# Four conditioning sums of layer 2, moved from the steps of one attention to the steps of the other

### Which function is being tuned?

```python
for l in range(DEPTH):
    mod = (jax.nn.silu(cond) @ P['ada_w'][l] + P['ada_b'][l])[:, None, :]    # 1024 x 6144, for c and for c_ctx
    sh1, sc1, g1, sh2, sc2, g2 = jnp.split(mod, 6, axis=-1)
    h = rms_norm(x, P['norm1_g'][l]) * (1 + sc1) + sh1
    ...   # layer 1: convolution and 8-head attention; layer 2: differential attention, 8 heads x 2 maps
    x = x + g1 * out
    h = rms_norm(x, P['norm2_g'][l]) * (1 + sc2) + sh2
    x = x + g2 * hier_moe(h, P, l)
```

### Which lines change?

Only the sum of part 1 stays in layer 1's attention, at step 2. The sums of parts 2, 3, 4 and 5 are made at steps 2, 7, 12 and 17 of layer 2's attention and turned at steps 5, 10, 15 and 20. Their sixteen pieces of weights move in the ring's order from behind layer 1's key/value weights to behind layer 2's projection weights.

```diff
-        yield pair(0), pair(1), pair(TURN_LAG), pair(OUT_LAG)
+        yield pair(0), pair(1), pair(TURN_LAG), pair(OUT_LAG), DIFF_ADA_AT_STEP.get(s), DIFF_ADA_AT_STEP.get(s - ADA_LAG)
...
-ADA_AT_STEP = {2 + 5 * i: (1, 1 + i) for i in range(5)}
+ADA_AT_STEP = {2: (1, 1)}
+DIFF_ADA_AT_STEP = {2 + 5 * i: (1, 2 + i) for i in range(4)}
...
             if out is not None:
                 g.add(("o", l, out), DIFF_OUT_BY[out % NT])
+            if sums:
+                g.add(("ada",) + sums, "s")
+            if columns:
+                g.add(("adaT",) + columns, "v")
...
             for b in range(12):
                 out.append((("w_qkv", b), ("qkv", b, 2)))
+            for s in sorted(DIFF_ADA_AT_STEP):
+                ada(*DIFF_ADA_AT_STEP[s])
...
 # TensorE, at the end of a step of layer 2's attention
+                    if sums:
+                        ada_sums(*sums)
+                    if columns:
+                        ada_columns(*columns)
...
 # ScalarE, at the end of a step, ahead of the squares of a finished head
+                    if sums:
+                        ada_copy(*sums)
...
 # VectorE, at the end of a step
+                    if columns:
+                        ada_columns(*columns)
```

More of the change, by code:

```diff
@@ L223, in psum_order @@
             g.add(("kT", l, h), "v")
-        for scores, combined, turned, out in diff_steps() if l else ():
+        for scores, combined, turned, out, sums, columns in diff_steps() if l else ():
             if scores is not None:
@@ L868, in diff_attention @@
                 is_read(pe, ("kT", 1, HEADS - 1))
-                for scores, combined, turned, out_of in diff_steps():
+                for scores, combined, turned, out_of, sums, columns in diff_steps():
                     if scores is not None:
```

### What does the profiler show before the change?

One profiled execution on the slowest core, in us unless ns is written; L12 is line 12 of the kernel. 1 busy time (PEld: TensorE's weight loads), 2 busy tenths in 40 slices (PEclk: granted clock), 3 DMA queues, 4 the chain that ended last, 5 costly groups with the idle time before them and its releaser, 6 DMA issues.

```text
span 1119.4 us, 20330 instructions
## 1 busy us (share of the span) xinstructions
PE 958.4 (86%) x7602; PEld 639.0 (57%) x7602; DVE 486.2 (43%) x1245; ACT 333.5 (30%) x849; POOL 137.0 (12%) x193
## 2 busy tenths in 40 slices
PE   5899798999679988887869999887977898888877
PEld 3446655555465554545548888755546554555554
DVE  3069977531453433333340044397135443233325
ACT  3211344450423222222241111387023332222222
POOL 1400140000221100000000050500022100000000
PEclk8999899899879999999989999998987999999999
DMA  9999734692268999999973233300225999999994
GB/s 347 299 317 351 287 118 154 242 354 79 75 272 359 418 416 417 418 418 418 417 265 125 81 108 121 105 1 1 76 75 209 373 418 414 418 418 417 418 418 158
DMA packets 84910, 302.05 MB, mean 270 GB/s; under 512 B 5540, under 2 KB 34448, under 8 KB 68464
## 3 DMA queue, kind: packets, MB, share of 16 engines
q1 hardware_dynamic: 81584, 291.03, 66.8%
q0 software_dynamic: 2832, 8.61, 2.8%
q10 hardware_dynamic: 432, 1.57, 0.3%
HBM read 291.87 MB, written 9.32 MB: 269 GB/s over the span
## 4 chain that ended last, share of the span: by engine, by line
PE 48%; DMA 29%; DVE 16%; issue 3%; ACT 3%; POOL 1%; SPq 1%; DVEq 0%; ACTq 0%; POOLq 0%
DMA ring<-in_moe_w_up_dram 27%; PE banks L691 26%; PE banks L1022 5%; DVE a L1611 5%; PE banks L700 3%; PE banks L1066 3%; PE banks L729 2%; PE banks L1017 2%; DVE a L1546 2%; PE banks L1045 1%; DVE negmax L1697 1%; DVE rt L1546 1%; PE banks L1085 1%; DMA bc<-in_moe_be_dram 1%; PE banks L1050 1%
## 5 line engine op out<-in xcount | busy, mean ns | idle before, releaser
L691 PE MATMUL banks<-ring,h_and_rows 128*128 128x256 f32 (+1 forms) x720 | 155.2, 379 | 1.6 <-ACT h_and_rows L1241 1.6
L691 PEld LDWEIGHTS banks<-ring,h_and_rows 128*128 128x128 f32 x720 | 135.9, 193 | 21.4 <-DMA ring<-in_ev_w_in_dram 1.7
L1320 ACT ACTIVATE a<-banks 32x256 f32<-32x256 f32 (+1 forms) x208 | 88.3, 425 | 198.2 <-PE banks L1045 99.1
L1642 DVE SCALAR_TENSOR_TENSOR xT<-banks,mod,xT 128x128 f32<-128x128 f32 x352 | 118.6, 410 | 58.6 <-PE banks L1066 58.6
L1066 PE MATMUL banks<-a 128*128 128x384 f32 x352 | 129.2, 511 | 3.7 <-ACT a L1320 3.3
L691 PE MATMUL banks<-h_and_rows,ring 128*128 128x384 f32 x384 | 127.9, 493 | 1.6 <-ACT h_and_rows L1241 1.6
L1022 PE MATMUL banks<-ring,a 128*32 128x128 f32 x2560 | 91.0, 301 | 39.6 <-DMA ring<-in_moe_w_up_dram 37.6
L1546 DVE TENSOR_TENSOR a<-a,banks 64x128 f32<-64x128 f32 (+1 forms) x64 | 21.7, 340 | 236.4 <-ACT a L1303 236.4
L1022 PEld LDWEIGHTS banks<-ring,a 128*32 128x32 f32 x2560 | 80.0, 121 | 64.4 <-issue 61.3
L691 PEld LDWEIGHTS banks<-h_and_rows,ring 128*128 128x128 f32 x384 | 73.0, 192 | 53.7 <-issue 3.5
L1066 PEld LDWEIGHTS banks<-a 128*128 128x128 f32 x352 | 65.3, 196 | 46.0 <-ACT a L1320 4.6
(11 more groups left out here) (297 smaller groups left out, 1134.2 us busy)
## 6 DMA issues: line engine op xcount, KB each, us to landing
ring<-in_ada_w_dram SPq DMA_DIRECT2D x44, 1024.0 KB, 8.0
ring<-in_moe_w_gate_dram SPq DMA_DIRECT2D x44, 1024.0 KB, 16.5
ring<-in_moe_w_up_dram SPq DMA_DIRECT2D x44, 1024.0 KB, 18.6
ring<-in_moe_w_down_dram SPq DMA_DIRECT2D x44, 1024.0 KB, 17.9
h_and_rows<-in_moe_w_gate_dram SPq DMA_DIRECT2D x20, 1024.0 KB, 15.9
h_and_rows<-in_moe_w_up_dram SPq DMA_DIRECT2D x20, 1024.0 KB, 18.0
h_and_rows<-in_moe_w_down_dram SPq DMA_DIRECT2D x20, 1024.0 KB, 16.2
ring<-in_od_w_qkv_dram SPq DMA_DIRECT2D x12, 1024.0 KB, 5.5
```

What stands on the lines that cost most here:

```text
L691: mm = pe.matmul(out, lhsT, rhs, start=(k == 0), stop=(k == len(pairs) - 1))
L1320: ins = act.activation(y_pair[q % BUFFERS][row:row + rows, width * b:width * b + width], work[3][rows * b:rows * b + rows, 0:width], ACT.Copy)
L1642: ins = ve.scalar_tensor_tensor(out=xT[:, c, a:b], in0=work_banks(l)[pair + k][:, a:b], scalar=mcol(l, 5, c, j), in1=xT[:, c, a:b], op0=AL ...
```

### What were the times without the change?

| what | value |
|---|---|
| time, median of 3 runs (lowest to highest) | 1119.99 us (1116.03 to 1121.34) |
| the profiled execution: time, span | 1121.07 us, 1119.4 us |
| busy in the span: TensorE, VectorE, ScalarE, GpSimd | 958.4, 486.2, 333.5, 137.0 us |
| mean granted clock of TensorE | 0.945 of full speed |
| layer 1's attention, first to last step (from the timeline) | about 176.6 to 243.4 us |
| layer 2's projection, then its attention (from the chain) | 586.9 to 714.1, then 722 to 771 us |
| the two adds of one part's columns on VectorE | 0.175 and 0.174 us |

### Did it help?

Slower: a run takes 1.4% more time than it did.

| | before | changed |
|---|---|---|
| median beside each other (runs) | 1120.26 us (4) | 1135.91 us (4), 1128.13 to 1138.65 |
| ratio, 95% interval | | 1.0137 [1.0096, 1.0179] |
| the changed kernel once more, on another chip | 1117.84 us (23) | 1127.48 us (6), ratio 1.0099 [1.0066, 1.0132] |
| profiled execution: time, span | 1121.07, 1119.4 us | 1133.46, 1131.7 us |
| mean granted clock of TensorE in it | 0.945 | 0.939 |

The change makes the kernel 1.0 to 1.4% slower: 15.7 us by the first pair of medians, 9.6 us by the second.

What follows compares the result with a forecast made beforehand. It took TensorE to set the pace in layer 1's attention and VectorE in layer 2's. Its terms summed as 1120 - 11 + 14.4 = 1123.4, so 1123 us, range 1117 to 1129.

Steps and rivals of the forecast that it cites:

- the cost in layer 2's attention: Layer 2's attention, paced by VectorE: each added sum holds it about 3.3 us, with adds about 3.6, 14.4 us for four.
- the 0.35 us that the forecast put on top for VectorE's adds: Layer 2's attention: VectorE's two adds per sum, 0.175 + 0.174 us, come on top of the delay of about 3.3 us.
- I count 11 us saved: Layer 1's attention: at most 12.5 us from sums and turns leaving, about 1.5 us given back in waits on ScalarE's copies.
- next to nothing: Layer 1's attention, step 12: the sum is covered by the convolution's normalisation on VectorE, so removing its 3.57 us brings hardly anything.
- A little less if layer 1 also loses its clock drop: Layer 1's attention: losing its clock drop would bring the faster outcome a little under 1115.5 us.
- The way it could have ended faster: Layer 2's attention: TensorE runs ahead, 2 us lost per sum, full 12.5 us saved: 1115.5 us; faster by over 0.5%: 0.07.

### Why was the prediction wrong?

It forecast 1123 us, a gain of 11 us in layer 1's attention less a cost of 14.4 us in layer 2's, and at most 1129 us. Measured were 1135.91 us, and on a second chip 1127.48 us, which lies below that bound.

**The main cause of the slowdown is the cost in layer 2's attention, and it was forecast rightly.** VectorE sets the pace there and has scores only some 0.3 us ahead of need, so what TensorE does ahead of the next scores is waited for. The turning of the heads and the attention took 80.99 us with the four sums and 67.18 us without: 13.8 us for 14.3 us of sums, 14.4 forecast. With the sums added there and layer 1 left as it was, the kernel took 13.2 us more. Matmuls alone at the same four places, without loads, copies, turns and adds, cost 6.6 us for every 7.0 us of their own time: TensorE's time makes the cost, not the loads or the other engines. A sum of 3.57 us would cost 3.2 us by that, and 3.2 to 3.45 us were measured, so the 0.35 us that the forecast put on top for VectorE's adds shows at most in part.

**The step that failed is the gain in layer 1, "I count 11 us saved".** The attention of layer 1 became 4.0 us shorter between the profiled executions (68.0 to 64.0 us). The mechanism of the sum was right as far as it went: three sums were on the chain of waits, and the fourth lay under VectorE's normalisation of the convolution. But it priced that covered sum at "next to nothing", to be lost or kept at no cost. The covered sum did something: it kept TensorE at work while VectorE normalised. Without it TensorE waited 2.84 us there, the granted clock behind the wait was 0.50 and 0.55 for 12 us, and scores of 0.86 us took 1.59 us. The proof is a kernel with more to do: the changed kernel with one sum's worth of matmuls put back at that step, on data already there, had full clock from then on. From the start of the normalisation's reciprocal on VectorE to the output projection the kernel before took 34.3 us, the changed kernel 31.7 us (28.7 us in its second profile, 28.4 to 28.6 us in five more kernels with the same sums in layer 1), and the one with the matmuls put back 26.1 us. So 5.6 us of the gain went to the clock in the first profile, 2.3 to 2.6 us in the others.

The rest of the miss is size. The kernel with the matmuls put back took 55.85 us for the whole attention, two kernels that keep the five sums there took 65.5 us at full clock: with the clock held the removal brings 9.6 us, not 11. These 1.4 us and the 5.6 us of the clock are the 7 us that the profiled pair lacks. In all the kernel with the matmuls put back took 1119.4 us, 0.8 to 1.1% (9 to 13 us) under the changed one, of which some 5 us are in the stretch behind, told next. "A little less if layer 1 also loses its clock drop" had the sign of the clock turned about: the kernel before lost a little at 200 to 212 us, the changed one more.

**A second loss was not in the sum at all.** Behind the attention, from layer 1's output projection to the turning of layer 2's heads, the change alters only the order of loads, yet the changed kernel took 470.8 us in place of 467.7 (471.4 in a second profile, 466.1 in two other kernels with layer 1's sums as before). In it TensorE stops for 2.7 to 2.9 us in the sums of squares that open layer 2, and the spreading of the norm behind the stop runs at half clock; in the profiled pair this is the whole 3.2 us. The stop was there in the five profiles, of four kernels, whose layer 1 has no sum but the first and no other work in place of the rest, and in none of the other kernels; 128 empty instructions in layer 1's routing made it go. So where it falls hangs on the length of TensorE's instruction stream. In all five profiles a transfer of 16 KB on the DMA queue that carries instructions starts 0.2 to 0.3 us behind the start of the stop and takes 1.1 us, so TensorE most likely waits for instructions; why they come late there is not shown. Against the kernels with 466.1 us 1.8 to 2.9 us more come from layer 1's experts (243.3 us there, 245.1 and 246.1 us here), whose last products ran at half clock; the kernel before has that too, and so has a kernel with 16 matmuls ahead of layer 1's attention, which took 470.1 us without the stop. What decides the clock there is open.

With these two the sum comes out on the profiled pair: -4.0 in layer 1's attention, +3.2 behind it, +13.8 in layer 2, -0.7 elsewhere, +12.3 us of span. Nothing in the forecast let the clock or the stretch behind cost time.

**The way it could have ended faster was wrong.** TensorE does not make the sums up by running ahead in layer 2: 3.2 to 3.45 us were lost for each sum of 3.57, not 2.

**What the change could have been.** A sum is nearly free where another engine is the limit and nothing that this engine waits for stands behind it in TensorE's order. Parts 2 and 3 at steps 9 and 12 of layer 1's attention, part 4 in layer 2's attention, part 5 behind it, and the columns turned two steps behind their sums: 1108.64 us, 0.9924 [0.9904, 0.9945] of the kernel before. With the columns three steps behind, VectorE waited 3.8 us for the first part's columns ahead of the normalisation, and the same kernel took 1116.11 us.

### What carries over to other kernels?

Before work is taken from under another engine's wait as "covered, worth nothing", look at what the granted clock does behind a wait of that length elsewhere in the trace: here one covered sum of 3.6 us held 2.3 to 5.6 us. Work that is moved costs nearly its full time (3.2 to 3.45 us of 3.57 here) where the pacing engine has no input in hand, however idle the moved engine looks; compare when its input ends with when it is read. And a covered place holds only as long as no result that the covering engine needs stands behind the covered work in the same queue.

### What did the runs show of the hardware?

- TensorE's granted clock fell behind waits of 0.97 to 2.84 us in layer 1's attention, to 0.50, the 1.2 GHz level, and was back at 1.00 from 230 us on in one profile of the changed kernel (0.50 and 0.55 from 218 to 230 us) and from 224 us on in the other (0.50 from 212 to 218 us); the same work took 64.03 and 58.81 us. The Trainium skill, "TensorE: Matmul & The Clock Gate", section "Part 1: The HAM clock gate", says that half rate is the default state, which activity lifts, and that when it changes varies from run to run; the trace agrees, 0.50 behind the wait and 1.00 where the same step was filled.
- Adding 3.64 us of matmuls whose result nobody reads made a kernel 8 us or more faster: the clock behind them gave 2.3 to 5.6 us, and the stretch behind the attention was some 5 us shorter, a stop in the instruction stream and half clock at the experts' end among it.
- An empty instruction with a semaphore increment was far from free on TensorE: with 64 of them it stood 8.1 and 9.3 us at places where it waits 4.0 and 4.4 us without them.
- A stop of 2.7 to 2.9 us in TensorE's instruction stream, with no semaphore behind it, came and went with the number of instructions ahead of it; a 16 KB transfer on the queue of instructions starts 0.2 to 0.3 us into it in all five profiles that have it.
